# Trunk layer on eight cores: last key/value stage reordered, gate A merged first, constants and a quarter of the query weights loaded earlier

## The edit

- In the last pair's fill the units are dealt to the slots by fixed counts. At the end of a K or V block comes a unit of bank F1 (query, sums, score or turn) before the next block. Keys have four homes in place of two; band scores move in VectorE's and ScalarE's order accordingly. Most units of the projections and all pv units come behind the chain, and the last pair's `raw_outputs` and `turn_o` come ahead of them.
- Branch A is weighed and turned by TensorE before branch B's last projection; B's follows in `finish`, in halves. Before, B was first.
- The constants of `finish` are loaded during the mixers, in homes freed for that. The first half of the query weights is split in two quarters: one is loaded after the second V block, the other after the output weights.
- In `finish` the first turn of x1 is placed inside the output product, the second inside the first query product.

The core of the diff (hunks that only rename tiles are left out):

```diff
+    def load_tail(self, sp):
+        for dst, name in ((self.x1, "x_rows"), (self.iota, "iota16")):
+            sp.dma_start(dst, self.dram[name]).then_inc(self.arrived, 16)
+
+    def load_rest(self, sp):
+        for half in (0, 1):
+            sp.dma_start(self.gain[OWN * half:OWN * half + OWN],
+                         self.dram["norm_ffn"][half:half + 1].partition_broadcast(OWN)).then_inc(self.arrived, 16)
+        for dst, name in ((self.gain_cols, "gain_cols"), (self.of_half, "of_half"), (self.place_of, "place_of")):
+            sp.dma_start(dst, self.dram[name]).then_inc(self.arrived, 16)
...
-        va = lambda t: (raw_v if t < 2 else vT)[:, t % 2, :]
+        va = lambda t: (vT if t < 2 else raw_v)[:, t % 2, :]
+        ka = lambda j: (raw_k if j < 2 else raw_v)[:, j % 2, :]
...
+            small_consts.load_tail(sp)
+            sp.wait_ge(pool_front.sem, pool_front.after("qd1", PAIRS - 1))
+            small_consts.load_rest(sp)
             sp.wait_ge(*w.low_at(w.n - 1, PAIRS + 1))
             sp.dma_start(late[:, 2], proj_dram[2]).then_inc(proj_in[2], 16)
 
+            out_part, (query_hi, query_lo), query_src = for_finish[0], for_finish[1], for_finish[2]
+            sp.wait_ge(pe_values.sem, pe_values.after("v", 1))
+            for half, tile in enumerate((query_hi, query_lo)):
+                sp.dma_start(tile[:, :, 0:D // 4], query_src[0][0, half]).then_inc(query_src[1][0], 16)
             sp.wait_ge(pe_values.sem, pe_values.after("v", NT - 1))
-            for dst, src, arrived in for_finish:
-                for n in (0, 1):
-                    sp.dma_start(dst[:, KD // 2 * n:KD // 2 * n + KD // 2], src[n]).then_inc(arrived[n], 16)
+            dst, src, arrived = out_part
+            for n in (0, 1):
+                sp.dma_start(dst[:, KD // 2 * n:KD // 2 * n + KD // 2], src[n]).then_inc(arrived[n], 16)
+            for half, tile in enumerate((query_hi, query_lo)):
+                sp.dma_start(tile[:, :, D // 4:D // 2], query_src[0][1, half]).then_inc(query_src[1][1], 16)
...
             def keys(j):
                 pe(pe_band, "k", j)
-                if j >= 2:
-                    pe(pe_score, "score", j - 2)
-                act.copy(ka_raw[:, j % 2], ps[:, F0, :]).then_inc(act_band.sem, 1)
+                act.copy(ka(j), ps[:, F0, :]).then_inc(act_band.sem, 1)
                 act.wait_ge(act_band.sem, act_band.after("k", j))
-                act.activation(ka_sq[:, j % 2], ka_raw[:, j % 2], ACT.Square).then_inc(act_band.sem, 1)
-                w.high(act, PAIRS + 1, (j,))
+                act.activation(ka_sq[:, j % 2], ka(j), ACT.Square).then_inc(act_band.sem, 1)
+                if j:
+                    w.high(act, PAIRS + 1, (j,))
 
             def band_start():
+                keys(0)
                 pe(pe_asked, "q")
                 act.copy(qa_tm[:].rearrange("p j d -> p (j d)"), ps[:, F1, 0:PAIRS * HW]).then_inc(act_asked.sem, 1)
                 act.activation(qa_sq[:].rearrange("p j d -> p (j d)"), ps[:, F1, 0:PAIRS * HW], ACT.Square).then_inc(act_asked.sem, 1)
-                keys(0)
+                w.high(act, PAIRS + 1, (0,))
...
                 def values(t):
                     pe(pe_values, "v", t)
+                    if t >= 2:
+                        pe(pe_score, "score", t)
                     act.copy(va(t), ps[:, F0, :]).then_inc(act_v.sem, 1)
...
                 roots(0)
-                keys(1)
...
                 values(0)
+                exps(2)
                 values(1)
-                exps(2)
                 roots(3)
                 turned_probs(1)
                 values(2)
                 exps(3)
+                values(3)
                 turned_probs(2)
-                values(3)
+                raw_outputs(PAIRS - 1)
                 turned_probs(3)
+                act.wait_ge(merge_biased, 1)
                 for j in range(PAIRS):
                     outputs(j)
+                    if j in (0, 2):
+                        act.activation(gates[:, j // 2], gates[:, j // 2], ACT.Sigmoid).then_inc(merge_gates, 1)
...
+                    raw_outputs(p)
                 else:
                     band_start()
                     token_major(p, "turn_v", v_tok)
                     band()
-                raw_outputs(p)
-            act.wait_ge(merge_biased, 1)
-            for g in (1, 0):
-                act.activation(gates[:, g], gates[:, g], ACT.Sigmoid).then_inc(merge_gates, 1)
...
-                UNITS = (K[0] * 4 + [("q", 0)] + K[0] * 2 + [("q", 0)] + K[0] * 2
-                         + K[1] * 4 + [("sums", 0)] + K[1] * 4
-                         + K[2] * 3 + [("sums", 1)] + K[2] + [("turn_q", 0)] + K[2] * 4
-                         + [("score", 0)] + K[3] * 6 + [("score", 1)] + K[3] * 2
-                         + V[0] * 4 + [("sums", 2)] + V[0] * 3 + [("turn_p", 0)] + V[0]
-                         + V[1] * 2 + [("score", 2)] + V[1] * 6
-                         + V[2] + [("sums", 3)] + V[2] * 2 + [("turn_p", 1)] + V[2] * 3 + [("score", 3)] + V[2] * 2
-                         + V[3] * 4 + [("turn_p", 2)] + V[3] * 4
-                         + EARLY * 4 + [("turn_p", 3)] + [("pv", 0)] + EARLY + [("pv", 1), ("pv", 2)] + EARLY + [("pv", 3)]
-                         + [("proj_a", 0)] * 3)
-                US = {"k": 0.69, "v": 0.69, "q": 1.7, "turn_q": 0.25, "sums": 0.85, "score": 0.8, "turn_p": 0.45, "pv": 0.9, "proj": 1.0,
-                      "proj_a": 1.0}
-
+                PROJ, ONCE = [("proj", 0)], lambda name, j=0: [(name, j)]
+                SLOTS = [K[0] * 4 + ONCE("q") + K[0] * 4 + ONCE("q") + K[1] * 2,
+                         K[1] * 6 + ONCE("sums") + K[2] * 3 + ONCE("sums", 1) + K[2],
+                         K[2] * 2 + ONCE("turn_q") + K[2] * 2 + ONCE("score"),
+                         K[3] * 6,
+                         ONCE("score", 1) + K[3] * 2 + ONCE("sums", 2) + V[0],
+                         V[0] * 4 + ONCE("turn_p") + V[0],
+                         V[0] * 2 + ONCE("score", 2) + V[1] * 4,
+                         V[1] * 4 + ONCE("sums", 3) + V[2] * 2,
+                         V[2] * 2 + ONCE("turn_p", 1) + V[2] * 4 + ONCE("score", 3),
+                         V[3] * 8 + ONCE("turn_p", 2),
+                         PROJ * 3]
+                REST = (ONCE("turn_p", 3) + PROJ * 2 + ONCE("turn_o") + ONCE("pv") + PROJ + ONCE("pv", 1) + ONCE("proj_a")
+                        + ONCE("pv", 2) + ONCE("proj_a") + ONCE("pv", 3) + ONCE("proj_a") * 2)
                 def __init__(self):
-                    self.units = self.UNITS
-                    self.start()
+                    self.units, self.n, self.spent = sum(self.SLOTS, []) + self.REST, 0, 0.0
+                    self.counts = iter([len(slot) for slot in self.SLOTS])
 
                 def us(self, u):
-                    return self.US[u[0]]
+                    return 0.0
+
+                def slot(self, name):
+                    self.go(next(self.counts))
...
-            pe.wait_ge(act_o.sem, act_o.after("o", PAIRS - 1))
-            pe.sem_inc(passed, 1)
-            project_a(HEADS // 2 - 1)
-            turn_o(PAIRS - 1)
             pe.wait_ge(dve_tail.sem, dve_tail.after("o", PAIRS - 1))
             pe.sem_inc(passed, 1)
-            for k in range(HEADS - 2, HEADS):
-                ins = project_b(k)
-            ins.then_inc(projected_b, 1)
+            project_b(HEADS - 2)
+            pe.wait_ge(merged_a, 1)
+            pe.sem_inc(passed, 1)
+            for b in range(KD // 2):
+                pe.matmul(ps[:, (PAIR[0], TURN[0])[b // 2] + b % 2, 0:P], gates[:, 0, P * b:P * b + P], ident[:], start=True, stop=False)
+            project_b(HEADS - 1)
...
                     if f is None and l == 3:
+                        w.low(dve, PAIRS + 1, (2,))
+                        band_scores(0)
+                    if f is None and l == 4:
                         band_scores(1)
                         band_inverse(0)
+                    if f is None and l == 5:
                         w.low(dve, PAIRS + 1, (3,))
-                    if f is None and l == 4:
                         band_inverse(1)
-                    if f is None and l == 5:
-                        band_scores(2)
...
-                    if f is None and c == 3:
-                        band_scores(3)
-                    if f is None and c == 2:
-                        band_inverse(3)
+                    if f is None and c % 2:
+                        band_scores({3: 2, 1: 3}[c])
+                    if f is None and c % 2 == 0:
+                        band_inverse({2: 2, 0: 3}[c])
...
             dve.wait_ge(merge_gates, 1)
-            dve.wait_ge(projected_b, 1)
-            dve.tensor_tensor(gates[:, 1], gates[:, 1], ps[:, MERGE_B, :], ALU.mult).then_inc(merged_b, 1)
+            dve.wait_ge(projected_a, 1)
+            dve.tensor_tensor(gates[:, 0], gates[:, 0], ps[:, MERGE_A, :], ALU.mult).then_inc(merged_a, 1)
...
```

(92 more changed lines are left out.)

65 lines of the change are left out of this document (30 added, 35 removed).

## The program it belongs to

```python
h = rms_norm(x, norm_mix_w)
qa, ka, va, qkv_b, a_b, beta_b, gate_b, merge_raw = jnp.split(h @ w_in, IN_OFFSETS, axis=-1)
o_a = chunk_band_attention(qa, ka, va, ...)      # own chunk + 8 previous chunks, 8 heads of 64
o_b = gated_deltanet(qkv_b, a_b, beta_b, gate_b, ...)   # chunked delta rule, 8 heads of 128
gates = jax.nn.sigmoid(merge_raw + b_merge)
mixed = gates[..., 0, :] * (o_a @ w_proj_a) + gates[..., 1, :] * (o_b @ w_proj_b)
x = x + mixed @ w_out
h2 = rms_norm(x, norm_ffn_w)
# PEER: 8 heads, top 16 of 128 x 128 product keys, a row of 1024 floats of `down` and of `up` for each
q = h2 @ w_query
expert_idx, gate = top16(q1 @ keys_1, q2 @ keys_2)
act = gelu(sum(h2 * expert_down[expert_idx]))
x = x + sum(gate * act * expert_up[expert_idx])
```

## Where the time went without the edit

| | |
|---|---|
| time, median of 3 runs | 628.28 us (625.58 to 628.33) |
| the profiled execution | 628.9 us, span of its slowest core 627.1 us (cores 615.0 to 627.1) |
| busy in the span | PE 462.2 us (74%), DVE 343.3 (55%), POOL 215.3 (34%), ACT 167.4 (27%) |
| moved | 127.40 MB, of it 67.12 MB by the indirect gathers |
| chain that ended last, by engine | DMA 17%, POOL 12%, issue 5%, PE 3%, DVE 1% |

### One profiled run, no edit

How to read it: one execution, slowest core, us unless ns; L and a number is a source line. 1 busy time by engine, 2 the same in 40 slices (tenths; PEclk the granted TensorE clock), 3 DMA queues, 4 the chain that set the end, 5 groups by cost and what they waited for, 6 DMA issues and landing times. The chain is left out here.

```text
span 627.1 us, 8845 instructions; the slowest of 8 cores (615.0 to 627.1 us)
## 1 busy us (share of the span) xinstructions
PE 462.2 (74%) x3320; PEld 288.6 (46%) x3320; DVE 343.3 (55%) x861; ACT 167.4 (27%) x308; POOL 215.3 (34%) x214
## 2 busy tenths in 40 slices
PE   2697999899999999998899887830754444345536
PEld 1354687668876787765676545520210100011101
DVE  3748476468767875753643212485655555564341
ACT  2536542246254425535212131203000100100000
POOL 0431704010404050010100000178788877666800
PEclk9798799999999999999999999985866766666767
DMA  8812984505320631095030497699999999999992
GB/s 232 248 34 74 257 273 158 202 1 180 126 68 2 214 94 64 33 310 196 1 136 1 132 346 233 225 295 324 361 321 321 327 322 331 324 320 317 332 313 78
DMA packets 30842, 127.40 MB, mean 203 GB/s; under 512 B 4408, under 2 KB 5176, under 8 KB 27088
## 3 DMA queue, kind: packets, MB, share of 16 engines
q0 software_dynamic: 18432, 67.12, 32.7%
q1 hardware_dynamic: 12368, 59.72, 29.6%
HBM read 126.54 MB, written 0.28 MB: 202 GB/s over the span
## 5 line engine op out<-in xcount | busy, mean ns | idle before, releaser
L1802 DVE SCALAR_TENSOR_TENSOR pf_product<-query_w,pf_h_rows 128x1024 f32<-128x1024 f32 x57 | 70.0, 1227 | 72.8 <-DMA query_w<-in_down,pf_index 71.0
L1616 PE MATMUL ps<-out_w,pf_spread 128*64 128x512 f32 x160 | 59.1, 882 | 55.9 <-DVE pf_spread L1813 38.4
L1546 POOL DMA_INDIRECT query_w<-in_down,pf_index x57 | 60.6, 1064 | 75.6 <-DVE pf_rest L1765 52.4
L53 PE MATMUL ps<-h_lo,w_hi 128*128 128x512 f32 x160 | 72.2, 451 | 10.5 <-issue 4.3
L55 PE MATMUL ps<-h_hi,w_hi 128*128 128x512 f32 x160 | 64.1, 401 | 0.0
L54 PE MATMUL ps<-h_hi,w_lo 128*128 128x512 f32 x160 | 64.1, 401 | 0.0
L1616 PE MATMUL ps<-pf_up_rest,pf_spread 128*64 128x512 f32 x96 | 35.5, 875 | 34.8 <-DVE pf_spread L1813 25.6
L1616 PEld LDWEIGHTS ps<-out_w,pf_spread 128*64 128x64 f32 x160 | 14.3, 193 | 99.7 <-DVE pf_spread L1813 44.9
L1551 POOL DMA_INDIRECT out_w<-in_up,pf_index x40 | 46.9, 1174 | 12.3 <-issue 11.9
L453 POOL TENSOR_SCALAR late<-late,mb_gcol 128x128 f32<-128x128 f32 x32 | 23.4, 747 | 73.9 <-DMA late<-rows_dram 73.9
L53 PEld LDWEIGHTS ps<-h_lo,w_hi 128*128 128x128 f32 x160 | 30.9, 193 | 27.7 <-issue 16.1
(11 more groups left out here) (279 smaller groups left out, 916.5 us busy)
## 6 DMA issues: line engine op xcount, KB each, us to landing
late<-in_w_small SPq DMA_DIRECT2D x18, 1024.0 KB, 7.8
late<-in_w_kv SPq DMA_DIRECT2D x24, 512.0 KB, 8.5
late<-in_w_proj SPq DMA_DIRECT2D x3, 2048.0 KB, 12.6
out_w<-in_w_out SPq DMA_DIRECT2D x2, 2048.0 KB, 13.8
query_w<-in_w_query SPq DMA_DIRECT2D x2, 2048.0 KB, 25.5
late<-in_w_query SPq DMA_DIRECT2D x2, 2048.0 KB, 18.1
mb_x<-in_xT SPq DMA_DIRECT2D x4, 512.0 KB, 10.0
late<-rows_dram SPq DMA_DIRECT2D x8, 256.0 KB, 5.8
```

What stands on the lines that cost most here:

```text
L53: pe.matmul(out, w_hi, x_lo, start=first, stop=False)
L1546: pool.indirect_dma_start(down_slot(n), None, down_dram, rows(n)).then_inc(down_in[n % DOWN_RING], 16)
L1616: ins = pe.matmul(ps[halves[half], bank, part], x, weights[:, columns[half]][:, part], start=first, stop=last)
L1802: dve.scalar_tensor_tensor(out=product[:, n % 2, :], in0=down_slot(n), scalar=1.0, in1=h_rows[:], op0=ALU.mult, op1=ALU.mult, accum_out=do ...
```

## Forecast, written ahead of the run

The gather stage (DMA 0.94 busy, 311 GB/s) sets the end and TensorE the pace ahead of it. Savings of 4.5 + 3 + 0.7 + 1.6 = 9.8 us, less about 1 us, gave 619.0 us, 80% range 614 to 625.

## Measured

New time over old: 0.9838, so faster.

The changed kernel takes 618.02 us (median of 4, 614.71 to 620.55) against 628.31 us on the same chip: 0.9838 of the time before, 95% interval 0.9801 to 0.9875. The profiled execution took 619.12 us; its cores span 603.5 to 617.3 us (before 615.0 to 627.1).

What follows compares the result with a forecast made beforehand.

Steps and rivals of the forecast that it cites:

- What is saved ahead of the gathers comes out at the end: Gather stage: the change only lets it start sooner; same bytes at the same rate, so savings come out almost whole.
- Borders: Key and value block borders, TensorE waiting 0.77 to 1.07 us for ScalarE's copy: five of eight counted at 0.9 us, 4.5 us.
- Chain's tail: TensorE from 352 to 381, 5.8 us idle: projections between pv products and behind the chain credited with 3 us.
- Early merge: Merging branch A early takes branch B's 0.69 us multiply off the path, counted as 0.7 us.
- The final stage: Residual addition 0.6 us sooner with constants in early, plus 1 us from overlap under the output product: 1.6 us.
- The 1 us for half of the addition and of the turn under the product: Final stage: half of the residual addition and of the turn falls under the output product, saving 1 us more.
- The 0.6 us for the late constant: Final stage: the last constant holds the residual addition until 388.61, product ending at 387.99; early constants start it 0.6 us sooner.
- The deduction of 1 us for new waits: About 1 us taken off the gain for new waits and for late query weights that now meet the first gathers.
- The early loads: Constants loaded ahead of the final stage: credited only with starting the residual addition 0.6 us sooner.

## Looking back

### Why the prediction was right, and where its sizes were off

The prediction said 619.0 us, made of five borders at 0.9 us, 3 us from projections around the pv products and behind the chain, 0.7 us from the early merge of one branch and 1.6 us in the final stage, less 1 us for new waits. These terms give 8.8 us, which is 619.5 us; the forecast was put 0.5 us lower without a term for it. The kernel takes 618.02 us, 0.9838 of before (0.9801 to 0.9875).

**Main cause.** TensorE's idle time ahead of the gathers. On one core it fell from 12.4 us (6.42 + 5.93) to 3.1 us (1.52 + 1.57) between the start of the last head pair and the final stage, which therefore starts 9.3 us sooner after that pair's start. Another 0.9 us comes at that stage's own start, where eight turns of branch A are already done. With both placements of products undone, borders bare (a border is the change from one key or value block to the next in the one PSUM bank) and the projections back in the chain, the kernel took 630.5 us, 1.0048 of before, although everything else of the change was in it: the gain is made by the order of products on one engine. That kernel ends above the one before since it has eight bare borders where that one had seven, and since some of its cores ran at a lower granted clock (0.85 to 0.94) ahead of the gathers, for a cause that no run shows.

**What is saved ahead of the gathers comes out at the end: right.** The gather stage took 223.10 us before and 222.81 us after on the same core, at 302 and 303 GB/s, and 222.5 us in both as the mean of the eight cores. It began sooner and ended sooner by as much.

**Borders, 4.5 us forecast: right in kind, too small.** The price of 0.9 us each was right and the count was not: the forecast took five, and on every core seven borders waited, 5.75 us in sum; one wait of 0.58 us was left. That is 5.2 us of idle time, and an estimate of 6.1 us from start to start (seven borders before at 0.16 us more each, one after: a product inside a block starts 0.23 us after the one before, while its modelled end is at 0.39). Bare borders put back cost 1.2% of the time (624.92 us), and each of the eight waited 0.77 us or more. The Trainium skill, "PSUM — Partial Sum Buffer", section "PSUM bank collisions raise a hardware error", says that two engines must not be on the same bank and quadrant at once and to guard with semaphores by bank. By that rule a block must not begin in the bank while ScalarE reads it, and only a product into another bank can fill the time; the traces agree, as the same waits vanish where one stands there.

**Chain's tail, 3 us forecast: right.** The waits of 0.92, 0.60, 0.98 and 0.47 us, 2.97 us in sum, are gone. Putting the projections and the last output back where they were cost 3.6 us in the trace (621.45 us for the kernel) and brought them back one by one, with a new one of 0.42 us.

**Early merge, 0.7 us forecast: too large.** TensorE's wait ahead of the final stage's first product went from 1.43 to 1.19 us only, as half of branch B's multiply still stands there. The eight turns of branch A that left the final stage (0.89 us) cost 1.1 us of TensorE's time ahead of it, so they pay only where TensorE would have been idle. No run took the merge apart.

**The final stage, 1.6 us forecast: nothing on five of the eight cores.** This step failed in part. From the output product's start to the first gather those five cores took 21.54 or 21.55 us before and the changed kernel takes 21.53 or 21.54 on seven. The 1 us for half of the addition and of the turn under the product was not there to gain: on a core that the constant did not hold, TensorE had waited only 0.23 us between the two turns, and the turns themselves take it as long as before wherever they stand. The 0.6 us for the late constant was read on one core, from the output product's end; the addition could have begun 3.8 us after that product's start, as it does now, and it was TensorE's turn that the constant held. It cost 1.2 us on that core, the slowest, 0.6 us on one other and nothing on five.

**The deduction of 1 us for new waits: not needed.** No stage shows it. The total came close because the borders saved about 1.6 us more than forecast, the merge and the final stage about 2 us less, and small waits in the chain fell by another 0.9 us or so, which nothing in the forecast named: misses on both sides that nearly cancel.

**The early loads: the step that the prediction misjudged most.** It counted them as 0.6 us, the wait seen in the trace of before. With both loads undone the kernel took 624.67 us, 0.9939 of before: they protect 1.0% of the time, 6.3 us, ten times that. The wait in the old trace was short because the stage began 27 us after the last 8 MB of weights were issued. The same change lets it begin after 21.7 us, and then the constants, 32 KB taking 8.4 us, stand behind weights still on their way, and the residual addition waits 10.87 us. The turn placed inside the output product also moved the time by which the last constant must be in, from about 6.5 to about 5.7 us after that product's start. With only the query weights late the kernel took 617.21 us, so their early load brings nothing by itself; with only the constants late it took 618.6 us. Either load alone is nearly enough, neither is not.

### What to carry to other kernels

A copy out of the one bank that a stream of accumulations uses stopped TensorE at each bare border here, 0.93 us from start to start; a ready product into another bank placed there took the wait away. Count every border in the trace rather than guess how many are covered. Products that depend on nothing were worth most behind the end of the dependent chain, where they covered its last copies, not inside it. Moving an instruction under another one gains only the idle time that stood around it: look for a wait of that engine first. And a transfer that hides exactly under a stage stops hiding when the stage is made shorter: when work ahead is cut, look at what lands just in time, small constants issued behind megabytes above all, and price the earlier load at the new length of the stage, not at the wait in the old trace.

### What the runs showed of the hardware that was not expected

With both early loads undone (the small constants, and a quarter of the query weights) TensorE stood mostly idle while it waited for the constants, and its granted clock fell after that. Core 1, three windows of the final stage of that kernel (us; busy us by engine, TensorE's first; then its granted clock, the DMA share and GB/s):

```profile
370.00:376.00 6.00, 2.10 (x20) 1.34 (x16) 0.42 (x1) 0.00 (x0) 0.00 (x0) 0.99 0.90 222
376.00:382.00 6.00, 5.86 (x35) 3.17 (x36) 1.87 (x4) 2.00 (x3) 0.00 (x0) 0.73 1.01 313
382.00:388.00 6.00, 4.93 (x46) 3.43 (x44) 0.99 (x6) 1.48 (x4) 0.00 (x0) 1.00 1.00 341
```

Busy 2.10 of 6 us at a clock of 0.99, it then worked at a mean of 0.73, which is a part of the window at 1.2 GHz and the rest at 2.4 GHz, and from 382 on at full clock. A late constant thus costs its wait and also slower products just behind it. For the whole final stage of that core:

```profile
364.49:392.91 28.42, 22.54 (x172) 14.66 (x174) 6.90 (x32) 6.25 (x12) 0.00 (x0) 0.94 0.86 261
```

The stage takes 28.42 us in place of 22.89, 5.5 us more. The same 172 products are busy for 22.54 us in place of 21.01, so 1.5 us of the 5.5 is the lower clock and 4.0 us is idle time. From the output product's start to the first gather seven of the eight cores show a granted clock of 0.83 to 0.94, and the eighth, which waited least for the constant, 1.00. In the changed kernel the clock is 1.00 there on seven cores and 0.92 on one.
